# Delta rule: the query's part of the state product is scaled after the product instead of before it

## Reference: what the change touches

The program computes two layers of a hybrid encoder for a prompt of 512 tokens and a sample of 32. The change touches only the gated delta rule of the first layer (4 heads of width 128, chunks of 64 tokens; `ab_mixer` calls it once for the prompt and once for the sample). The line that matters is the one for `o` in `step`: the query of each token is scaled by `exp(gcc)` and multiplied with the state `S`, and an inner product of the chunk is added.

## Time and profile before

| measure | value |
|---|---|
| median of three runs | 1620.27 us (1618.24 to 1622.35) |
| the profiled execution's own time | 1626.08 us |
| its span | 1622.7 us |
| TensorE matmul busy | 1581.3 us, 97% of the span |
| TensorE weight load busy | 1522.8 us, 94% |
| VectorE busy | 657.1 us, 40% |
| ScalarE busy | 570.2 us, 35% |
| GpSimd busy | 616.9 us, 38% |
| mean granted TensorE clock | 0.989 of full speed |

### The profile page before, as it was taken

How to read it: one execution, slowest core, us unless ns; L and a number is a source line. 1 busy time by engine, 2 the same in 40 slices (tenths; PEclk the granted TensorE clock), 3 DMA queues, 4 the chain that set the end, 5 groups by cost and what they waited for, 6 DMA issues and landing times.

```text
span 1622.7 us, 31792 instructions
## 1 busy us (share of the span) xinstructions
PE 1581.3 (97%) x13497; PEld 1522.8 (94%) x13497; DVE 657.1 (40%) x1236; ACT 570.2 (35%) x1012; POOL 616.9 (38%) x513
## 2 busy tenths in 40 slices
PE   8999998999999999999999999999999999999998
PEld 8999986888998999999999998689889999999998
DVE  4484147354435532322223534844254223222244
ACT  5123245334445431322223322853354223131332
POOL 3754201112571334444344442025524344344451
PEclk9999989999999999999999999999999999999999
DMA  5223111003240232232322323013402322323221
GB/s 153 89 79 92 68 54 60 2 2 110 86 156 27 78 105 79 84 99 78 105 78 80 103 79 134 13 53 101 133 27 78 105 79 80 103 79 102 81 79 56
DMA packets 123061, 131.85 MB, mean 81 GB/s; under 512 B 6285, under 2 KB 115122, under 8 KB 122930
## 3 DMA queue, kind: packets, MB, share of 16 engines
q1 hardware_dynamic: 118128, 125.24, 24.0%
q10 hardware_dynamic: 4802, 4.66, 0.9%
HBM read 122.44 MB, written 7.45 MB: 80 GB/s over the span
## 4 chain that ended last, share of the span: by engine, by line
PE 47%; issue 31%; POOL 17%; DVE 3%; ACT 1%; DMA 1%; POOLq 0%; ACTq 0%; DVEq 0%
PE LP L821 37%; POOL wl L712 17%; PE LP L1197 3%; PE LP L924 1%; PE MP L971 1%; DMA stage<-in_w_in_ab 1%; PE MP L945 0%; PE MP L962 0%; PE MP L1037 0%; PE MP L1197 0%; PE MP L1181 0%; PE MP L1173 0%; PE MP L1054 0%; PE MP L1289 0%; PE MP L1284 0%
## 5 line engine op out<-in xcount | busy, mean ns | idle before, releaser
L712 POOL TENSOR_TENSOR wl<-stage,wh 128x512 fp32r<-128x512 f32 x428 | 576.7, 1379 | 812.2 <-ACT wh L1570 799.8
L821 PE MATMUL LP<-xh,wh 128*128 128x272 f32 x2112 | 441.7, 290 | 9.4 <-DVE xl L2123 5.3
L821 PE MATMUL LP<-xl,wh 128*128 128x272 f32 x2112 | 436.8, 288 | 0.0
L821 PE MATMUL LP<-xh,wl 128*128 128x272 f32 x2112 | 436.7, 288 | 0.0
L1570 ACT CAST wh<-stage 128x2048 fp32r<-128x2048 f32 x107 | 203.8, 1905 | 445.4 <-PE LP L821 419.7
L821 PEld LDWEIGHTS LP<-xh,wh 128*128 128x128 f32 x2112 | 332.2, 189 | 12.5 <-DVE xl L2123 6.8
L821 PEld LDWEIGHTS LP<-xl,wh 128*128 128x128 f32 x2112 | 332.8, 189 | 0.0
L821 PEld LDWEIGHTS LP<-xh,wl 128*128 128x128 f32 x2112 | 331.2, 189 | 0.0
L821 PE MATMUL LP<-hl,wh 128*128 128x272 f32 x1024 | 211.2, 288 | 0.0
L821 PE MATMUL LP<-hh,wh 128*128 128x272 f32 x1024 | 210.7, 287 | 0.0
L821 PE MATMUL LP<-hh,wl 128*128 128x272 f32 x1024 | 210.5, 287 | 0.0
(11 more groups left out here) (409 smaller groups left out, 1707.6 us busy)
## 6 DMA issues: line engine op xcount, KB each, us to landing
stage<-in_w_up SPq DMA_DIRECT2D x32, 1024.0 KB, 5.4
stage<-in_w_down SPq DMA_DIRECT2D x32, 1024.0 KB, 5.2
stage<-in_w_in_ab SPq DMA_DIRECT2D x13, 1024.0 KB, 5.3
stage<-in_w_xkv SPq DMA_DIRECT2D x8, 1024.0 KB, 5.3
stage<-in_w_in_c SPq DMA_DIRECT2D x6, 1024.0 KB, 5.1
stage<-in_w_out_ab SPq DMA_DIRECT2D x4, 1024.0 KB, 9.4
stage<-in_w_xq SPq DMA_DIRECT2D x4, 1024.0 KB, 5.3
stage<-in_w_xo SPq DMA_DIRECT2D x4, 1024.0 KB, 5.2
```

Of the source, the lines that this page charges most:

```text
L712: pool.tensor_tensor(wl[s][:, part], stage[s][:, part], wh[s][:, part].bitcast(f32), ALU.subtract).then_inc(w_lo, 1)
L821: mm = pe.matmul(LP[:, 2 * slot + half, 0:b - a], weights, X[part][k][:, a:b], start=(first and n_ == 0), stop=(last and n_ == 2), skip_gr ...
```

```diff
@@ list of turns
-        FIRST_TURNS = [(kind, j) for kind in ("k", "v", "g") for j in (0, 1, TT)] + [
-            (kind, j) for kind in ("g", "k", "v") for j in (2, 3)]
-        GROWS = [j for kind, j in FIRST_TURNS if kind == "g"]
+        FIRST_TURNS = [(kind, j) for kind in ("k", "v") for j in (0, 1, TT)] + [
+            (kind, j) for kind in ("k", "v") for j in (2, 3)]
+        KEYS = [j for kind, j in FIRST_TURNS if kind == "k"]
@@ TensorE, turn_in
-                    elif kind == "g":
-                        mm = pe.matmul(MP[:, 0, h * P:h * P + P], gates[0:P, j, H + h:H + h + 1].to_broadcast([P, 128]),
-                                       chunk_upper[0:P, 0:P], start=True, stop=True, skip_group_check=True)
@@ TensorE, recurrence
-                        pe.wait_ge(grow_used, GROWS.index(j) + 1)
+                        pe.wait_ge(queries, KEYS.index(j) + 1)
...
-                        pe.wait_ge(rec_act, max(q - 1, 1))
+                        pe.wait_ge(rec_out, max(q - 1, 1))
...
-                                       S[:, old, h, :], start=(h == 0), stop=False, skip_group_check=True)
+                                       S[:, old, h, :], start=(h == 0), stop=True, skip_group_check=True)
...
                 else:
+                    pe.wait_ge(rec_act, q + 1)
                     for h in range(H):
                         mm = pe.matmul(state_bank(c)[old_rows(j, c), 128 * h:128 * h + 128], AT[j][p, h, :],
-                                       vnew[p, h, :], start=False, stop=True, skip_group_check=True)
+                                       vnew[p, h, :], start=(h == 0), stop=True, skip_group_check=True)
@@ ScalarE, turn_in
-                else:
-                    m = GROWS.index(j)
...
-                    inst = act.activation(grow[:, m % 2, :, 0:P],
-                                          MP[:, 0, 0:H * P].rearrange("p (h n) -> p h n", h=H), ACT.Exp)
@@ ScalarE, recurrence
-                if name == "o":
-                    q = CHUNKS.index((j, c))
-                    act.wait_ge(rec_pe, 3 * q + 3)
-                    act.copy(o_rows[j][chunks_of(j)[c], :, :],
-                             state_bank(c)[old_rows(j, c), :].rearrange("p (h n) -> p h n", h=H)).then_inc(rec_act, 1)
+                if name == "ws":
+                    q, r = CHUNKS.index((j, c)), old_rows(j, c)
+                    act.wait_ge(rec_pe, 3 * q + 1)
+                    act.wait_ge(sum_dve, 1)
+                    if q >= 2:
+                        act.wait_ge(rec_out, q - 1)
+                    for h in range(H):
+                        inst = act.activation(o_old[r, c, h, :], state_bank(c)[r, 128 * h:128 * h + 128], ACT.Copy,
+                                              scale=gsm[r, j, h:h + 1])
+                    inst.then_inc(rec_act, 1)
...
-                if what == ("norm", "sq", TT - 1, 0):
+                if what == ("norm", "sq", TT - 1, 1):
                     act.nop().then_inc(arena_free, 1)
@@ VectorE, sums of the gates
+            for o, i, n_, part in ((64, 0, 64, slice(0, TT)), (0, 64, 64, slice(0, TT)), (NS, 0, NS, slice(TT, NTOK))):
+                inst = dve.tensor_copy(gsm[o:o + n_, part, 0:4], gsm[i:i + n_, part, 4:8])
@@ VectorE, turn_in
+                    C = P // 2 if j < TT else P
+                    dve.tensor_copy(wq[j][:, :, C:C + P], ua[:, 0:H, a:a + P]).then_inc(queries, 1)
...
-                elif kind == "g":
-                    s = STREAM[j]
-                    dve.wait_ge(turn_used, use + 1)
-                    dve.wait_ge(inv_pe[s], count_of(INV_PE[s], "gram", ROUND[j]))
-                    qT = ua[:, 0:H, a:a + P]
-                    C = P // 2 if j < TT else P
-                    dve.tensor_tensor(wq[j][:, :, C:C + P], qT, grow[:, GROWS.index(j) % 2, :, 0:P], ALU.mult
-                                      ).then_inc(grow_used, 1)
@@ VectorE, recurrence
+                else:
+                    r = old_rows(j, c)
+                    dve.wait_ge(rec_pe, 3 * q + 3)
+                    dve.wait_ge(rec_act, q + 1)
+                    dve.tensor_tensor(o_rows[j][p, :, :], state_bank(c)[r, :].rearrange("p (h n) -> p h n", h=H),
+                                      o_old[r, c, :, :], ALU.add).then_inc(rec_out, 1)
```

More of the change, by code:

```diff
@@ L233, in build_program @@
         assert 2 * H * 256 <= 2048
-        grow = delta_buf("grow", [128, 2, H, 128])
+        o_old = delta_buf("o_old", [128, 2, H, 128])
         vnew = delta_buf("vnew", [128, H, 128])
@@ L333, in build_program @@
                                               for e in ("pe", "act", "dve", "pool")]
-        rec_pe, rec_act, rec_dve = sem("rec_pe"), sem("rec_act"), sem("rec_dve")
+        rec_pe, rec_act, rec_dve, rec_out = sem("rec_pe"), sem("rec_act"), sem("rec_dve"), sem("rec_out")
         sum_pe, sum_act, sum_dve = sem("sum_pe"), sem("sum_act"), sem("sum_dve")
         neg_ready = sem("neg_ready")
-        turn_done, turn_used, grow_used = sem("turn_done"), sem("turn_used"), sem("grow_used")
+        turn_done, turn_used, queries = sem("turn_done"), sem("turn_used"), sem("queries")
         s_loaded = sem("s_loaded")
@@ L531, in build_program @@
         TURNS = [x[1:] for x in DELTA if x[0] == "turn"]
-        assert len(set(TURNS)) == len(TURNS) == 4 * NTOK + TT
+        assert len(set(TURNS)) == len(TURNS) == 3 * NTOK + TT
         SUMS = ((128, slice(0, TT), 0), (NS, slice(TT, NTOK), 4 * H * TT))
@@ L1350, in layer_end @@
                     pe.wait_ge(rec_dve, 2 * len(CHUNKS))
-                    pe.wait_ge(rec_act, len(CHUNKS))
+                    pe.wait_ge(rec_out, len(CHUNKS))
                     pe.wait_ge(turn_used, len(TURNS))
@@ L1833, in turn_in @@
                                         bank[:, 0:H * 64].rearrange("p (h n) -> p h n", h=H))
-                else:
-                    m = GROWS.index(j)
-                    if m >= 2:
-                        act.wait_ge(grow_used, m - 1)
-                    inst = act.activation(grow[:, m % 2, :, 0:P],
-                                          MP[:, 0, 0:H * P].rearrange("p (h n) -> p h n", h=H), ACT.Exp)
                 inst.then_inc(turn_used, 1)
@@ L1878, in norm @@
                     if h == 0:
-                        act.wait_ge(rec_act, CHUNKS.index((j, len(chunks_of(j)) - 1)) + 1)
+                        act.wait_ge(rec_out, CHUNKS.index((j, len(chunks_of(j)) - 1)) + 1)
                     inst = act.activation(kd[j][0:P, h, :], o_rows[j][0:P, h, :], ACT.Square,
```

## The result

The changed kernel takes 1614.95 us (median of 22 runs, 1609.79 to 1623.69), the kernel before 1619.76 us beside it (22 runs, 1615.52 to 1625.02): ratio 0.9974, 95% interval 0.9962 to 0.9987. The forecast was 1616.3 us. The profiled execution after the change took 1612.02 us, with a span of 1610.3 us and a mean granted clock of 0.992, against 1622.7 us and 0.989 before. That is 12.4 us between two single profiles where the medians are 4.8 us apart, so a good part of the profiled difference is not the change's, and the clock has to be read first.

What follows compares the result with a forecast made beforehand. TensorE's ordered list was taken to bound the delta stage. 3.2 us in the first round, about 2 less 0.6 us in the second, less 1 us of new waits: about 4 us less, 1616.3 us, between 1612.8 and 1620.8.

Steps and rivals of the forecast that it cites:

- The first round: Delta stage, three interleaved tiles: gate turns of 1.09, 1.09 and 1.00 us go, nearly all of 3.2 us gained.
- The second round: Delta stage, chain through VectorE: the 2.00 us turn becomes a shorter key turn; about 2 us gained less 0.6 us.
- new waits: Second round, where TensorE already waits for VectorE now and then: the adds load VectorE, 1 us given back.
- The longer key turn: Second round, VectorE: first key turn with two multiplications and a copy replaces the 1.21 us query scaling; 0.2 to 0.9 us lost.
- The add on VectorE: Each of nine chunks: an added VectorE step of about 0.69 us, estimated from a multiplication out of PSUM.
- late behind a weight cast of ScalarE: Scaled reads run beside the state's update; `o` late only behind a weight cast, absorbed by the following wait for weights.
- the unlikely case in which the time rises: Adds and key turns precede the inversion's subtractions, five chunks cost about 1 us each, clock drops: about 1622 us; slower 0.07.

Runs made afterwards that it cites:

- the keys stand late: Changed kernel with the second round's keys and values at their old places, two steps later, gate places left empty: 1614.14 us, ratio 0.9964 to the kernel before.

## Why the prediction was right, and which of its steps were wrong

**The main cause.** The five gate turns were products in TensorE's ordered list, and that list sets the length of the delta stage. "At one clock" is the span of a kernel read at a mean granted clock of 0.990 from a line through its runs. Put back on TensorE alone, with no reader, the turns cost 6.2 us at one clock (1620.3 against 1614.1 us); issued four times over they cost 13.3 us more, and 15 x 0.89 us from the row of a repeated turn make 13.4 us. With the turns and what hung on them removed but the old recurrence kept (which leaves out the scaling of the queries' part), the kernel took 1614.1 us at one clock, just what the whole change takes. The kernel before takes 1622.1 to 1622.6 us at that clock. So removing the turns makes the gain, 6.2 of 8.0 us by TensorE's time in them, and the new recurrence is neutral on balance, to the half microsecond by which the kernel before differs between two series of runs.

**The first round: right.** The forecast expected that nearly all of the three gate turns of the first round, 3.2 us, would be gained, as neighbouring levels follow without a gap. From the sample tile's first mask product to the first product with the values it is 28.24 us after the change (272.44 to 300.68) and 31.34 us with the turns put back (272.90 to 304.24), both at full clock: 3.1 us.

**The second round and the end: under-sized.** The forecast gave the second round 1.4 us net, took 1 us off for new waits, and gave the end of the stage nothing; with the 3.2 us its terms add up to 3.6 us, which it rounded to 4. At one clock 8.0 us are gained, of which the first round has 3.1 and the end 1.2 (next point), so 3.7 us are left, worked out as the rest. Most of it stands in the second round. From its first mask product to the first state product of tile 2 it took 53.29 us before at a granted clock of 0.94 (317.04 to 370.33), and 52.34 us after at 0.90 (307.78 to 360.12); length times clock gives about 50.1 and 47.1 us, an estimate of 3.0 us at full clock. The rows come near it with 2.6 us: two gate turns of about 1.09 us are gone, and the waits of TensorE in this stretch add up to 3.73 us before and 3.31 us after. Some 0.7 us of the 8.0 us have no place found. The longer key turn cost what was said (TensorE waits 0.71 and 1.46 us there, for the inverse and for the new values `vnew`, against 0.21 and 1.04 us before, 0.9 us more). What was missed is that the places behind it close up: for example TensorE waited 1.12 us there until VectorE had read a result turn out of the shared bank; that wait is gone after the change, and is back with 0.97 us when the keys stand late. The three waits in the timeline of the kernel before:

```profile
325.98 0.68 PE L1197 MATMUL LP<-ident,TmT 64*64 64x64 f32 x16 [0.21 <-DVE TmT L2400]
327.71 1.15 PE L1289 MATMUL MP<-vnew,kd_s 32*128 32x128 f32 x8 [1.04 <-DVE vnew L2420]
...
345.15 0.66 PE L1181 MATMUL MP<-ident,ua 128*128 128x128 f32 x4 [1.12 <-DVE z L2366]
```

**The add on VectorE: its gain at the end was missed.** From the last `ws` (the product with the state) to the first product of the second panel of output weights it is 15.58 us before (386.00 to 401.58) and 15.57 us with the old recurrence (377.53 to 393.10), against 14.36 us after the change (375.81 to 390.17) and 14.34 us with the gate turns back beside the new recurrence (379.12 to 393.46). Before, ScalarE had to finish a cast ahead of the copy of the last rows; after, VectorE adds them while ScalarE casts. Lines of the kernel before, then of the changed kernel, from their timelines (start, us, instruction):

```profile
390.85 0.62 ACT L1894 CAST y_split<-z 128x512 fp32r<-128x512 f32 x1 [4.58 <-DVE z L2366]
391.50 0.58 ACT L1871 COPY ua<-MP 64x512 f32<-64x512 f32 x1
```

```profile
380.65 0.62 ACT L1890 CAST y_split<-z 128x512 fp32r<-128x512 f32 x1 [2.63 <-DVE z L2366]
380.65 0.69 DVE L2426 TENSOR_TENSOR ua<-MP,o_old 64x512 f32<-64x512 f32 x1
```

Counted from the start of the last `o` (389.51 and 379.31 us) the rows are ready 2.57 us later before and 2.03 us later after. That is 0.5 of the 1.2 us; in the same norm the multiplication by the row scales took 1.46 us with the old recurrence and 0.77 us with the new one, for which no cause was sought; within the changed kernel too it takes 1.46 us at one place (366.81 us) and 0.69 us at another (377.62 us).

**The new waits: smaller than feared, where they were named.** The forecast had `o`, the inner product of a chunk, late behind a weight cast of ScalarE and the delay absorbed by the wait for weights that follows. It is late by 0.67 us there, and the product with the weights starts at 366.52 us after a wait of 0.47 us where it was 0.94 us before, so at full clock it is absorbed. With the scaled reads and the adds done twice, 16.4 us more work cost 2.2 us at one clock.

**The clock: the step that failed.** The forecast named a lower clock only inside the unlikely case in which the time rises. In fact it took back about half of the gain: in a second series, beside each other, the kernel before ran at a mean granted clock of 0.9931 and the changed kernel at 0.9899, which is 4.1 us at 1.27 us for 0.001, and of 8.5 us at one clock 4.6 us are left in the medians (1620.14 and 1615.52 us). The kernel before itself had 0.9917 in an earlier series, so the size of this fall is rough. The time came out near the forecast by luck: two errors, a gain of 8 instead of 4 us and a clock that took about 4 us, nearly cancel.

Where the half clock comes in, the profiles show, each for one execution. At the start of the second round, in windows of 11 to 15 us, the clock is 0.74 in the changed kernel, 0.66 to 0.76 in four other profiles without gate turns, 0.84 in the kernel before, and 1.00 with the turns put back, once or four times. Over the whole second round it is 0.90 in all five profiles without the turns, 0.94 in the kernel before and 0.97 in the two with the turns put back. From 0.94 to 0.90 in some 53 us lowers the clock of the whole span by about 0.0013, less than half of the fall. At the end of the stage `o` waits 0.67 us or more for ScalarE's reads; four of the six profiles with the new recurrence then show half clock, and neither of the two with the old one does. In a second profile of the changed kernel:

```profile
365.78 1.49 PE L1291 MATMUL MP<-vnew,AT 64*64 64x128 f32 x8 [0.67 <-ACT o_old L1866]
367.20 2.07 PE L1281 MATMUL MP<-S,wq 128*128 128x128 f32 x8
```

There the stretch from this tile's first `ws` to the next tile's takes 11.73 us, against 10.90 us in the profile in which the clock stayed full. These are two levels, 2.4 and 1.2 GHz: eight matmuls take 1.16 or 2.07 us. The Trainium skill names these two states of the gate in "TensorE: Matmul & The Clock Gate", Part 1, and says that how many matmuls run cold varies from run to run of one kernel. The runs agree: the changed kernel alone shows mean clocks of 0.985 to 0.995 and spans of 1622.0 to 1608.1 us.

**What stays open.** Why the clock falls there. My theory was that the wait for `vnew` ahead of the second round's `ds`, the product that updates the state, causes the half clock behind it, and it fell: with the keys moved back that wait was gone, and the clock of the stretch was again 0.74. But another wait of 1.25 us took its place, so idle time as such is not ruled out. Over the eight profiles, the stretch kept the full clock in the two with the turns put back, where TensorE waits at most 0.45 us at a time, and lost it in the six others, where it waits once for 1.0 to 1.5 us.

Idle time is not needed for a fall, though. In the changed kernel the clock also fell at about 308.7 us, behind small products of the 32-token sample tile, with TensorE busy, as the profile shows it, for all of the 16 us around it; a second profile of the same kernel kept the full clock at this place. The window (length, busy us of PE, PEld, DVE, ACT and POOL, granted clock, DMA share, GB/s) and lines of TensorE's timeline there:

```profile
301.00:317.00 16.00, 16.00 (x217) 13.57 (x212) 3.57 (x10) 4.17 (x11) 0.97 (x1) 0.89 0.01 2
```

```profile
306.78 1.07 PE L1194 MATMUL MP<-TmT,kbe 32*128 32x32 f32 x8
...
308.73 0.99 PE L1194 MATMUL LP<-neg_g,chunk_upper 64*64 64x256 f32 x4
309.50 1.07 PE L1194 MATMUL LP<-ident,gates 64*64 64x64 f32 x16
```

The last two kinds take 0.60 and 0.63 us at full clock. So the kind of products there is a rival that remains, and neither was tried alone. Nor is it settled which part of the change lowers the mean clock: without the turns but with the old recurrence it was 0.9918, level with the kernel before, although its one profile too shows 0.76 at the start of the second round.

## What to carry to other kernels

Where one engine walks an ordered list without gaps, price a removed step by its own row, and test that twice: put the step back alone, and issue it several times. If the time rises by the row's amount both times, neither the step itself nor more of it falls into slack; repeating alone leaves open whether the first issue filled a gap. When single runs differ by more than the effect, plot the span against the mean granted clock of each run and compare kernels at one clock; then ask separately what the change does to the clock. Pieces moved to engines beside the list cost little, except where they stand behind a long instruction of their engine, and those places can be read from the trace before.

## What the runs showed of the hardware

The mean granted clock of one kernel's runs varied from 0.985 to 0.995 after the change and from 0.987 to 0.997 before, and 0.001 of it is worth about 1.3 us of a 1615 us span: more between two runs than the whole change. The clock fell to half in one profile of the changed kernel with TensorE busy for 16.00 of 16.00 us around the fall. On VectorE a copy of 128x512 f32 from SBUF took 0.43 us, an add of 64x512 f32 with one operand in PSUM 0.68 to 0.69 us. On ScalarE four scaled reads of 64x128 out of PSUM took 1.13 us, where one unscaled copy of 64x512 had taken 0.58 us.
